# Attention values and scores as 64x64 matmul tiles, values in two key halves

### Which function is being tuned?

```python
h = _rmsnorm(x, ln_g[l])
(qa, ka, va, za, qb, ckv, iq, ik, iw, zb, qc, kc, vc, zc, ga, gb, gc) = _split_cols(h @ w_in[l])
ya = _mixer_a(qa, ka, va, sink[l], t5_bias) * jax.nn.silu(za)
yb = _mixer_b(qb, ckv, iq, ik, iw, w_uk[l], w_uv[l], t5_bias) * jax.nn.silu(zb)
yc = _mixer_c(qc, kc, vc, c_rel_bias[l]) * jax.nn.silu(zc)
merged = (jax.nn.sigmoid(ga) * (ya @ w_pa[l]) + jax.nn.sigmoid(gb) * (yb @ w_pb[l])
          + jax.nn.sigmoid(gc) * (yc @ w_pc[l]))
x = x + merged @ w_o[l]

# inside a mixer, per head (A shown; B and C have the same core):
logits = jnp.einsum("bnqgrd,bnkgd->bngrqk", q, kb).astype(jnp.float32) * HEAD_DIM ** -0.5
m = jnp.maximum(jnp.max(logits, axis=-1, keepdims=True), sink_l)
p = jnp.exp(logits - m)
probs = p / (jnp.sum(p, axis=-1, keepdims=True) + jnp.exp(sink_l - m))
out = jnp.einsum("bngrqk,bnkgd->bnqgrd", probs.astype(vb.dtype), vb)
```

### What was edited?

The values of each group of four heads are computed with 64 keys on the rows of the array in one matmul instead of 128, so that two key halves are summed in the bank. The two row halves work at the same time on different head pairs and so on different banks, and change places after three steps. Four semaphores of TensorE's own order the writes of a row half to a bank after those of the other one, in the values and in the scores that follow. The scores of branches B and C are cut to 64 queries by 64 head dimensions, as those of branch A are already, and head pair 1 now comes first.

```diff
--- before.py
+++ after.py
@@ -343,6 +343,10 @@
         pT_ready = sem("pT_ready")
         pT0_copied = sem("pT0_copied")
         pT1_copied = sem("pT1_copied")
+        pv_t1_first = sem("pv_t1_first")
+        pv_t0_first = sem("pv_t0_first")
+        pv_t1_last = sem("pv_t1_last")
+        pv_t0_last = sem("pv_t0_last")
         pv_ready = sem("pv_ready")
         o_ready = sem("o_ready")
         y_ready = sem("y_ready")
@@ -407,17 +411,19 @@
                 return kT_a[:, p // 4, :]
             return (k_b if p < 16 else kT_c)[:, p % 8, :]
 
-        def band_cols(p, half):
-
-            cols = slice(HD * (p // 4), HD * (p // 4 + 1))
-            return v_mid[:, cols] if half == 0 else v_a[:, 1, cols]
-
-        def v_cols(p, kt, h):
-
+        def value_part(p, pair, n):
+
+            o = SROW
             if p < 8:
-                return v_a[:, kt, HD * (p // 4):HD * (p // 4 + 1)]
-            n = P * (p % 8) + HD * h
-            return (v_b if p < 16 else v_c)[:, kt, n:n + HD]
+                cols = slice(HD * (p // 4), HD * (p // 4 + 1))
+                if n == 2:
+                    return 0, slice(o, CH), v_a[:, 0, cols], slice(P, 2 * P), True, True
+                at = slice(HD * n, HD * (n + 1))
+                return 1, slice(o + at.start, o + at.stop), (v_mid, v_a[:, 1, :])[n][:, cols], at, n == 0, n == 1
+            kt, blk = (0, 1, 0)[n], slice(P * n, P * (n + 1))
+            m = (p + pair) % 8
+            v = (v_b if p < 16 else v_c)[:, kt, P * m:P * (m + 1)]
+            return int(n < 2), slice(o, CH), v, blk, n != 1, n != 0
 
         def scored_at(g):
 
@@ -1385,20 +1391,28 @@
                     if p == 16:
                         pe.wait_ge(act_evac, acts_before(AT["v", 0, 1] + 1))
                         pe.wait_ge(dve_evac, dves_before(AT["v", 0, 1] + 1))
-                    if p < 8:
-                        for half in range(2):
-                            for h in range(4):
+                    for step in range(6):
+                        if step == 3:
+                            pe.wait_ge(pv_t1_first, 4 * q + 4)
+                        if step == 5:
+                            pe.wait_ge(pv_t0_first, 4 * q + 4)
+                        for row in (1, 0):
+                            pair = step // 3 ^ row
+                            t, out, v, pt, first, last = value_part(p, pair, step % 3)
+                            k = slice(HD * row, HD * (row + 1))
+                            for h in (2 * pair, 2 * pair + 1):
                                 r = slice(HD * (h % 2), HD * (h % 2 + 1))
-                                mm(bank[5 + 2 * (h // 2)][r, SROW + HD * half:SROW + HD * (half + 1)],
-                                   band_cols(p + h // 2, half), probsT[:, h, HD * half:HD * (half + 1)],
-                                   start=True, stop=True)
-                    for blk, t, kt, first, last in (((1, 0, 0, True, True),) if p < 8 else
-                                                    ((0, 1, 0, True, False), (1, 1, 1, False, True),
-                                                     (2, 0, 0, True, True))):
-                        for h in range(4):
-                            r = slice(HD * (h % 2), HD * (h % 2 + 1))
-                            ins = mm(bank[4 + 2 * (h // 2) + t][r, SROW:CH], v_cols(p + h // 2, kt, h % 2),
-                                     probsT[:, h, blk * P:(blk + 1) * P], start=first, stop=last)
+                                ins = mm(bank[4 + 2 * pair + t][r, out], v[k, HD * (h % 2):HD * (h % 2 + 1)]
+                                         if p >= 8 else v[k, :], probsT[k, h, pt],
+                                         start=first and row == pair, stop=last and row != pair)
+                                if step == 1:
+                                    ins.then_inc(pv_t1_first, 1)
+                                if step == 2:
+                                    ins.then_inc(pv_t0_first, 1)
+                                if step == 4 and row == 0:
+                                    ins.then_inc(pv_t1_last, 1)
+                                if step == 5 and row == 1:
+                                    ins.then_inc(pv_t0_last, 1)
                     ins.then_inc(pv_ready, 1)
                 p = i + 1
                 if odd and p < NPAIR:
@@ -1413,22 +1427,18 @@
                     wait(pe, biased, 4 * p)
                     for t in (1, 0):
                         cols = s_of(p, t)
-                        if p < 8:
-                            for pair in range(2):
-                                for half in range(2):
-                                    q0 = P * t + HD * half
-                                    key0 = q0 - HD if t == 1 else 0
-                                    for h in (2 * pair, 2 * pair + 1):
-                                        r = slice(HD * (h % 2), HD * (h % 2 + 1))
-                                        ins = mm(bank[4 + h][HD * half:HD * (half + 1), cols],
-                                                 qT[0][r, p + pair, q0:q0 + HD], k_rows(p + pair)[r, key0:key0 + P],
-                                                 start=True, stop=True)
-                            continue
-                        for h in range(4):
-                            r = slice(HD * (h % 2), HD * (h % 2 + 1))
-                            m = (p + h // 2) % 8
-                            ins = mm(bank[4 + h][:, cols], qT[p // 8][r, m, t * P:(t + 1) * P],
-                                     k_rows(p + h // 2)[r, 0:P * (t + 1)], start=True, stop=True)
+                        for pair in (1, 0):
+                            if q >= 0 and t == 1:
+                                pe.wait_ge(pv_t1_last if pair == 1 else pv_t0_last, 2 * q + 2)
+                            for half in range(2):
+                                q0 = P * t + HD * half
+                                key0 = q0 - HD if p < 8 and t == 1 else 0
+                                keys = slice(key0, key0 + cols.stop - cols.start)
+                                for h in (2 * pair, 2 * pair + 1):
+                                    r = slice(HD * (h % 2), HD * (h % 2 + 1))
+                                    ins = mm(bank[4 + h][HD * half:HD * (half + 1), cols],
+                                             qT[p // 8][r, (p + pair) % 8, q0:q0 + HD], k_rows(p + pair)[r, keys],
+                                             start=True, stop=True)
                     ins.then_inc(scored, 1)
                 if not odd:
                     pe.wait_ge(norm_ready, 8 * q + 8)
```

### What did one profiled run look like?

How to read it: one execution, slowest core, us unless ns; L and a number is a source line. 1 busy time by engine, 2 the same in 40 slices (tenths; PEclk the granted TensorE clock), 3 DMA queues, 4 the chain that set the end, 5 groups by cost and what they waited for, 6 DMA issues and landing times.

```text
span 951.2 us, 13678 instructions
## 1 busy us (share of the span) xinstructions
PE 941.7 (99%) x5102; PEld 800.8 (84%) x5102; DVE 712.1 (75%) x1272; ACT 521.2 (55%) x892; POOL 23.9 (3%) x34
## 2 busy tenths in 40 slices
PE   9999999999999999999999999999999999999996
PEld 8888888888888888888888888888888888888885
DVE  7585756778747776877699788887988969876553
ACT  7564545456536565666556456554655645554442
POOL 0020000000011110000000000000000000000000
PEclk9999999999999999999999999999999999999998
DMA  9954753556567775556456566575565586655552
GB/s 344 341 183 136 257 167 135 190 217 237 203 165 220 216 220 185 188 187 239 169 173 199 201 197 211 176 247 177 191 222 199 193 319 209 224 181 177 177 177 88
DMA packets 57073, 193.51 MB, mean 203 GB/s; under 512 B 6448, under 2 KB 9392, under 8 KB 56368
## 3 DMA queue, kind: packets, MB, share of 16 engines
q1 hardware_dynamic: 54128, 188.71, 57.9%
q0 software_dynamic: 2304, 3.15, 1.9%
q10 hardware_dynamic: 576, 0.79, 0.2%
HBM read 187.38 MB, written 2.10 MB: 199 GB/s over the span
## 4 chain that ended last, share of the span: by engine, by line
PE 97%; DVE 1%; issue 1%; ACT 0%; POOLq 0%; POOL 0%; DVEq 0%; ACTq 0%
PE bank L1293 24%; PE bank L1303 13%; PE bank L1274 9%; PE bank L1275 9%; PE bank L1273 9%; PE bank L1342 8%; PE bank L1343 8%; PE bank L1344 8%; PE bank L1283 2%; PE bank L1242 2%; PE bank L1400 1%; PE bank L1430 1%; DVE w_lo L776 0%; PE bank L1423 0%; PE bank L1454 0%
## 5 line engine op out<-in xcount | busy, mean ns | idle before, releaser
L776 DVE TENSOR_TENSOR w_lo<-raw,w_hi 128x1024 fp32r<-128x1024 f32 (+2 forms) x326 | 374.0, 1174 | 72.5 <-ACT w_hi L552 69.2
L552 ACT ACTIVATE w_hi<-raw 128x1024 fp32r<-128x1024 f32 (+2 forms) x326 | 327.1, 1020 | 155.9 <-PE bank L1275 81.6
L1293 PE MATMUL bank<-hT,w_hi 128*128 128x512 f32 x976 | 236.8, 392 | 0.0
L1293 PEld LDWEIGHTS bank<-hT,w_hi 128*128 128x128 f32 x976 | 178.4, 188 | 35.0 <-DVE big L877 0.5
L1303 PE MATMUL bank<-hT,w_lo 128*128 128x256 f32 x976 | 132.1, 284 | 0.0
L1303 PEld LDWEIGHTS bank<-hT,w_lo 128*128 128x128 f32 x976 | 126.4, 191 | 6.6 <-issue 0.9
L1342 PE MATMUL bank<-w_hi,hT 128*128 128x512 f32 x284 | 110.5, 389 | 0.0
L1343 PE MATMUL bank<-w_lo,hT 128*128 128x512 f32 x284 | 110.5, 389 | 0.0
L1344 PE MATMUL bank<-w_hi,hT 128*128 128x512 f32 x284 | 110.5, 389 | 0.0
L1273 PE MATMUL bank<-w_hi,ybuf 128*128 128x512 f32 x264 | 103.1, 390 | 0.0
L1274 PE MATMUL bank<-w_lo,ybuf 128*128 128x512 f32 x264 | 102.7, 389 | 0.0
(11 more groups left out here) (189 smaller groups left out, 1009.9 us busy)
## 6 DMA issues: line engine op xcount, KB each, us to landing
raw<-in_w_s_dram SPq DMA_DIRECT2D x314, 512.0 KB, 4.4
bias_t<-in_bias_dram SPq DMA_DIRECT2D x24, 384.0 KB, 3.4
bias_t<-chosen POOLq DMA_DIRECT2D x16, 192.0 KB, 6.5
raw<-in_w_s_dram SPq DMA_DIRECT2D x6, 456.0 KB, 7.3
merged<-in_x_dram SPq DMA_DIRECT2D x2, 1024.0 KB, 13.5
raw<-in_w_s_dram SPq DMA_DIRECT2D x8, 256.0 KB, 3.1
big<-in_x_dram SPq DMA_DIRECT2D x1, 2048.0 KB, 9.5
big<-in_x_t_dram SPq DMA_DIRECT2D x7, 256.0 KB, 6.5
```

What stands on the lines that cost most here:

```text
L552: nc.scalar.activation(halves(g)[0], source(g), ACT.Copy).then_inc(hi_ready, 1)
L776: nc.vector.tensor_tensor(low, source(g), high.bitcast(F32), ALU.subtract).then_inc(lo_ready, 1)
L1293: ins = mm(bank[base(c) + n][:, :], wh[:, e, n * P:(n + 1) * P], hl_t[:, n_kt * j + e, :, :], start=j == 0 and e == 0, stop=last and e == ...
```

### How fast was the old version?

| | before |
|---|---|
| time, median of 3 | 952.92 us |
| the profiled execution: time, span in its profile | 953.01 us, 951.2 us |
| TensorE (PE) busy, share of the span | 941.7 us, 99% |
| VectorE, ScalarE busy | 712.1 us, 521.2 us |
| share of TensorE in the chain that ended last | 97% |
| granted TensorE clock | 0.997 of full |
| values, branches B and C (L1400) | 192 records |
| scores, branches B and C (L1430) | 128 records |
| values, branch A (L1392, L1400) | 64 and 32 records |
| scores, branch A (L1423) | 128 records |

### Faster or slower?

The kernel needs nearly the same time, 0.29% more.

The changed kernel takes 955.64 us (median of 7 runs, 955.48 to 955.98), against 952.94 us for the kernel before (7 runs, 952.53 to 953.11): 2.70 us more. The ratio is 1.0029 with a 95% interval from 1.0019 to 1.0038. The profiled execution took 955.96 us, with a span of 954.1 us and a granted clock of 0.997 of full (the upper level, 2.4 GHz), as before.

What follows compares the result with a forecast made beforehand. The prediction took TensorE to bound the kernel, busy for 99% of the span. Its terms summed as 0.7 - 0.5 + 1.2 + 1.6 = 3.0 us, for 955.9 us, with a range of 952.4 to 959.5.

Steps and rivals of the forecast that it cites:

- The pace of four small tiles: Values of branches B and C: 48 records at 129 ns per four of 128 columns, 0.09 us more per slot, 0.7 us.
- The values of branch A: Band values become 48 records, most of only 64 columns, over 4 slots: 0.2 to 1.9 us more, taken as 1.2.
- The waits: Issue stops until a write's end is reported: 0.05 to 0.1 us for each of two waits in 12 slots, 1.6 us.
- The scores of branches B and C: Scores cut to smaller tiles take about 1.45 us per slot, 0.06 less, times 8 slots: 0.5 us back.
- The way to the other side: Waits hide, four tiles near columns' pace: 0.15 us less for values, 0.2 for scores, 8 slots, 950.1 us; chance of faster 0.14.

### Why was the prediction right?

The change was forecast to cost 3.0 us and cost 2.70, and for the forecast reason in kind: small tiles remove no array work, and the new waits stop TensorE. But that the total came so close is luck: terms missed in opposite ways.

The values of a slot are now six steps of four matmuls, one on each 64x64 tile. The main cause of the measured outcome is the wait on TensorE's own matmuls that holds the values before their fourth step, with only one step between it and the write that it waits for. With the row halves of the array kept on their own banks and no waits in the values (a kernel that leaves one key half out and counts the other twice) the time was 953.71 us; with the same tiles, the same banks and the two waits put back it was 955.65 us, the time of the changed kernel (955.64). Of the two waits only the first shows in the trace: each of the 12 value slots loses about 0.18 us there, 2.1 us in all.

In the list below a set is the records that start together, one on each tile; a step of the values is two sets. The seam is the place where the values of a slot end and the scores begin.

- **The pace of four small tiles** was forecast as 129 ns for four records of 128 columns, because the 1.03 us of the older scores of branch A were divided by eight sets. That put 0.7 us on the values of branches B and C. It failed: the 1.03 us held a slow first set (160 ns) and the 219 ns before the next weights. Between them the sets start every 109 ns, with two tiles as with four, before and after. The term was zero, but for 10 ns where the values end (219 ns instead of 209 in the last value slot, which no scores follow).
- **The values of branch A** were given 1.2 us, between 0.2 if columns alone set the pace and 1.9 with a floor of 32 ns for each record. There is no such floor here: four records of 64 columns start every 58 ns, as two did before. This term was zero too; of the 0.24 us that such a slot lost, 0.18 are the wait before its fourth step and 0.07 the seam.
- **The waits** were given 1.6 us, 0.05 to 0.1 us for each of two waits per slot. The wait before the fourth step costs 0.18: 0.13 until the next set starts and 0.05 more until the loads run ahead of the matmuls again. Three of the four increments (one from each matmul of the step) that it waits for are 78 ns of that; with one increment for each semaphore the kernel took 954.50 us, 1.14 less. The wait before the sixth step, with two steps between it and its write, costs nothing. The set before the scores, where another new wait stands, became 67 ns longer in 7 slots of B and C and 66 ns in 4 of A, 0.7 us in all. Together that is 2.9 us. The prediction named the mechanism and the place (one step between write and wait) and took too little for it: this is the term whose size was wrong.
- **The scores of branches B and C** were to give back 0.5 us and gave 0.38. The saving is at the seam and not in the pace: the first set of scores takes 238 ns instead of 320, the last one before the next weights 248 instead of 209. With the scores alone changed the kernel took 952.57 us beside 953.00. How the 67 ns lost at the seam divide is not shown: one increment fewer on the semaphore took 25 ns off them, and the new wait, right behind an older one, is in the trace an instruction of its own of 51 ns that the kernel before does not have. No run took the waits before the scores out alone.
- **The way to the other side**, four tiles at a better pace than two, did not happen: the pace was already that of the columns, the same 109 ns.

So 1.9 us too much for the pace was made up by 1.3 us too little for the waits, 0.1 us too much given back by the scores, and 0.2 us that the trace shows before any changed instruction.

### What carries over to other kernels?

Where two tiles already fill the rows and columns of the array, four half-size tiles added nothing here; count the columns that each part of the array streams, before and after, and expect the same time. If small tiles need their own order on a bank, count the time between the write and the wait on it, not the steps: with four increments the set behind the wait started 455 ns after the last set that was waited for. One step of 128 columns left 0.18 us of loss and two hid the wait wholly; but two steps of 64 columns, in a run that did the third step twice, left a gap of 173 ns where 59 had been. And let one matmul, the last, raise the semaphore: four increments in place of one cost 0.08 us each time TensorE was held by them.

### What was not expected of the hardware?

- Sets of four records of 64 columns follow each other every 58 ns, so in 64x64 tiles a record can cost 14.5 ns. Inside a set the starts are 6 to 7 ns apart.
- A stopped stream pays twice. After each stop inside the values, and also at their start in the kernel before, the second set starts 160 ns after the first instead of 109 (107 instead of 58 with 64 columns).
- The stop behind a matmul of TensorE's own is a time from the write: with 128 columns and four increments 454 and 455 ns from the start of the last set waited for to the start of the set held back, in two places where streaming alone would take 340 and 327 ns, and 377 ns with one increment instead of four.
- Each increment of one semaphore by matmuls of one step delayed the waiting load by 26 ns (78 ns for three, 25 ns for one).
- A wait on a semaphore that has already been raised cost nothing that the trace shows: the set at the wait before the sixth step of the values follows at 109 ns. A wait right behind another one, though, stands in the trace as an instruction of its own of 51 ns.
